# Moving 12 q segments into the z stage and 9 v tiles into the o stage of a hybrid Mamba-2 / mLSTM layer

### What is the reference?

```python
u = rmsnorm(h, norm1_w) @ w_in                       # K = 2048
z, xBC, dt_raw, q, k, v, i_raw, f_raw, o_raw = jnp.split(u, IN_SPLITS, axis=-1)
...
y_seg, S = ssd_scan(xs, dt, A, Bm, Cm, S, L)         # 32 heads, state 64 x 128 each
h_seg, C, n, m = mlstm_scan(q, k, v, ig, lf, C, n, m, L)   # 8 heads, qk 128, v 256
y_ssd = rmsnorm((y_ssd + D * xs) * silu(z), ssd_norm_w)
y_ml = sigmoid(o_raw) * rmsnorm(h_ml, ml_norm_w)
h = h + concat([y_ssd, y_ml]) @ w_out
h = h + (silu(gate) * val) @ w_down                  # conv feed-forward, 5632 wide
```

### What was edited?

Segments 0 to 11 of q (heads 0 to 3, four weight units) become main steps of the z stage, behind its 40 tiles. Tiles 31 to 39 of v (the last block of 512 columns but for its first tile) become main steps of the o stage, ahead of its 40 tiles. In each block of v the sample's tile comes first. The moved pieces use the two PSUM banks and the staging buffers of the stage that takes them in, and ScalarE issues their stores. The side lists stay as they are and are spread over the new main lists.

```diff
+QK_SEGS, QZ, VO = 48, 12, 31
+V_ORDER = [9] + list(range(9))
-Z_STEPS = merge(halves("z", 40),
+Z_STEPS = merge(halves("z", 40) + halves("qk", QZ),
...
-QKV_STEPS = merge([("qk", n, h) for n in range(QK_SEGS) for h in range(2)] + halves("v", 40), QKV_SIDE)
+QKV_STEPS = merge([("qk", n, h) for n in range(QZ, QK_SEGS) for h in range(2)] + halves("v", VO), QKV_SIDE)
-O_STEPS = merge(halves("o", 40),
+O_STEPS = merge([("v", n, h) for n in range(VO, 40) for h in range(2)] + halves("o", 40),
...
+            def qk_seg(n, hf, b):
+
+                hh, sg = n // 3, n % 3
+                kind, k = ("q", hh) if hh < 8 else ("k", hh - 8)
+                o, w_ = QKSEG[sg]
+                if hf == 0 and sg == 0:
+                    unit(kind, k)
+                w = ring[SLOT[kind, k]]
+                for kc in range(8 * hf, 8 * hf + 8):
+                    m = e.matmul(bank(b)[:, 0:w_], lhsT=w[:, kc * 128:kc * 128 + 128], rhs=xnT[:, kc, 3 + o:3 + o + w_], start=kc == 0, stop=kc == 15)
...
+                elif st[0] == "qk":
+                    n, hf = st[1:]
+                    if hf == 0:
+                        e.wait_ge(s_act, at["z_ev", 38 + n] if n < 2 else at["qk_ev", n - 2])
+                    qk_seg(n, hf, n % 2)
...
+                elif st[0] == "v":
+                    n, hf = st[1:]
+                    c = V_ORDER[n % 10]
+                    if hf == 0 and n >= VO + 2:
+                        e.wait_ge(s_act, at["v_ev", n - 2])
+                    tok_tile("v", 3, xnT, 3 + OT[c], LT[c], bank((n - VO) % 2), False, n == 39, range(8 * hf, 8 * hf + 8))
...
+                    v = vb(zst_base + 2048 * (m % 4), 512)[:, 0:w_]
+                    e.activation(out=v, in_=bank(n % 2)[:, 0:w_], func=AF.Copy).then_inc(s_act, act("qk_ev", n))
+                    own()
+                    e.dma_start(out=qks[hh // 8, :, hh % 8, o:o + w_], in_=v).then_inc(s_zst[m % 4], n_zst[m % 4]("z_st", m))
...
+                    e.activation(out=v[0:LT[c], :], in_=bank(t % 2)[0:LT[c], :], func=AF.Copy).then_inc(s_act, act("v_ev", n))
+                    own()
+                    for r0, r1 in cut(LT[c]):
+                        e.dma_start(out=vsp[c, r0:r1, 1536:2048], in_=v[r0:r1, :]).then_inc(s_ob[t % 5], n_ob[t % 5]("ob_st", t))
```

More of the change, by code:

```diff
@@ L120, in halves @@
     return [(kind, i, h) for i in range(n) for h in range(2)]
-Z_STEPS = merge(halves("z", 40),
+QK_SEGS, QZ, VO = 48, 12, 31
+V_ORDER = [9] + list(range(9))
+QLAST = QK_SEGS - QZ + VO - 1
+Z_STEPS = merge(halves("z", 40) + halves("qk", QZ),
                 [("sl", 0), ("sl", 1), ("sxt", 0), ("sxt", 1), ("sbt",), ("sp", 0, 0), ("sp", 0, 1)] +
@@ L162 @@
 QKV_SIDE += [("rest",)] * 4
-QK_SEGS = 48
-QKV_STEPS = merge([("qk", n, h) for n in range(QK_SEGS) for h in range(2)] + halves("v", 40), QKV_SIDE)
-O_STEPS = merge(halves("o", 40),
+QKV_STEPS = merge([("qk", n, h) for n in range(QZ, QK_SEGS) for h in range(2)] + halves("v", VO), QKV_SIDE)
+O_STEPS = merge([("v", n, h) for n in range(VO, 40) for h in range(2)] + halves("o", 40),
                 [("ml", 9), ("cl", 0), ("cl", 1), ("kt", 9), ("kq", 9, 0), ("kq", 9, 1), ("sn0",), ("mp", 0, 0), ("mp", 0, 1)] +
@@ L658, in bt @@
                 m.then_inc(s_pe, pe("btr", c))
+            def qk_seg(n, hf, b):
[7 more added lines that the diff above has]
+                    m = e.matmul(bank(b)[:, 0:w_], lhsT=w[:, kc * 128:kc * 128 + 128], rhs=xnT[:, kc, 3 + o:3 + o + w_], start=kc == 0, stop=kc == 15)
+                if hf:
+                    m.then_inc(s_pe, pe("qk", n))
+                    if sg == 2:
+                        at["w_used", (kind, k)] = pe.n
             for st in Z_STEPS:
@@ L699, in pe_prog @@
                     n, hf = st[1:]
-                    hh, sg = n // 3, n % 3
-                    kind, k = ("q", hh) if hh < 8 else ("k", hh - 8)
-                    o, w_ = QKSEG[sg]
                     if hf == 0:
[L704 to L714, removed]
+                        e.wait_ge(s_act, at["qk_ev", max(n - 3, QZ - 1)])
+                    qk_seg(n, hf, n % 3)
                 elif st[0] == "v":
                     n, hf = st[1:]
-                    cbk, c = n // 10, n % 10
+                    cbk, c = n // 10, V_ORDER[n % 10]
                     if hf == 0:
                         e.wait_ge(s_act, at["v_ev", n - 3] if n >= 3 else at["qk_ev", QK_SEGS - 3 + n])
-                    tok_tile("v", cbk, xnT, 3 + OT[c], LT[c], bank(n % 3), c == 0, c == 9, range(8 * hf, 8 * hf + 8))
+                    tok_tile("v", cbk, xnT, 3 + OT[c], LT[c], bank(n % 3), n % 10 == 0, n % 10 == 9, range(8 * hf, 8 * hf + 8))
                     if hf:
@@ L801, in pe_prog @@
                     m.then_inc(s_pe, pe("yt", c, hf))
-            e.wait_ge(s_act, at["v_ev", 39])
+            e.wait_ge(s_act, at["v_ev", VO - 1])
             e.wait_ge(s_act, at["ygT", 8, 1])
@@ L824, in pe_prog @@
                     cbk, c = n // 10, n % 10
-                    if hf == 0 and n >= 2:
-                        e.wait_ge(s_act, at["o_ev", n - 2])
-                    tok_tile("o", cbk, xnT, 3 + OT[c], LT[c], bank(n % 2), c == 0, c == 9, range(8 * hf, 8 * hf + 8))
+                    if hf == 0:
+                        e.wait_ge(s_act, at["o_ev", n - 2] if n >= 2 else at["v_ev", 38 + n])
+                    tok_tile("o", cbk, xnT, 3 + OT[c], LT[c], bank((40 - VO + n) % 2), c == 0, c == 9, range(8 * hf, 8 * hf + 8))
                     if hf:
                         at["o", n] = pe.n
+                elif st[0] == "v":
[4 more added lines that the diff above has]
+                    tok_tile("v", 3, xnT, 3 + OT[c], LT[c], bank((n - VO) % 2), False, n == 39, range(8 * hf, 8 * hf + 8))
+                    if hf:
+                        at["v", n] = pe.n
                 elif st[0] == "kt":
@@ L1161, in act_prog @@
                         e.dma_start(out=zsp[n % 10, r0:r1, n // 10 * 512:n // 10 * 512 + 512], in_=stg[n % 4][r0:r1, :]).then_inc(s_zst[n % 4], n_zst[n % 4]("z_st", n))
+                elif st[0] == "qk" and st[2]:
+                    n = st[1]
+                    m, (o, w_), hh = 40 + n, QKSEG[n % 3], n // 3
+                    e.wait_ge(s_pe, at["qk", n])
+                    e.wait_ge(s_zst[m % 4], at["z_st", m - 4])
+                    v = vb(zst_base + 2048 * (m % 4), 512)[:, 0:w_]
+                    e.activation(out=v, in_=bank(n % 2)[:, 0:w_], func=AF.Copy).then_inc(s_act, act("qk_ev", n))
+                    own()
+                    e.dma_start(out=qks[hh // 8, :, hh % 8, o:o + w_], in_=v).then_inc(s_zst[m % 4], n_zst[m % 4]("z_st", m))
                 elif st[0] == "sxt":
@@ L1173, in act_prog @@
             for i in range(4):
-                e.wait_ge(s_zst[i], at["z_st", 36 + i])
+                e.wait_ge(s_zst[i], at["z_st", 36 + QZ + i])
             for i in range(3):
@@ L1182, in act_prog @@
                         continue
-                    m = n if st[0] == "qk" else QK_SEGS + n
+                    m = n - QZ if st[0] == "qk" else QK_SEGS - QZ + n
                     e.wait_ge(s_pe, at[st[0], n])
@@ L1190, in act_prog @@
                     else:
-                        L = LT[n % 10]
+                        L = LT[V_ORDER[n % 10]]
                         e.activation(out=qst[m % 3][0:L, :], in_=bank(n % 3)[0:L, :], func=AF.Copy).then_inc(s_act, act("v_ev", n))
@@ L1238, in og_store @@
             def og_store(n):
+                t = 40 - VO + n
                 e.wait_ge(s_dve, at["og", n])
                 for r0, r1 in cut(LT[n % 10]):
-                    e.dma_start(out=ogs[n % 10, r0:r1, n // 10 * 512:n // 10 * 512 + 512], in_=ob[n % 5][r0:r1, :]).then_inc(s_ob[n % 5], n_ob[n % 5]("og_st", n))
+                    e.dma_start(out=ogs[n % 10, r0:r1, n // 10 * 512:n // 10 * 512 + 512], in_=ob[t % 5][r0:r1, :]).then_inc(s_ob[t % 5], n_ob[t % 5]("ob_st", t))
             e.wait_ge(s_dve, at["ybf", 8])
@@ L1248, in act_prog @@
                     L = LT[n % 10]
+                    t = 40 - VO + n
                     e.wait_ge(s_pe, at["o", n])
-                    if n >= 5:
-                        e.wait_ge(s_ob[n % 5], at["og_st", n - 5])
-                    e.activation(out=ob[n % 5][0:L, :], in_=bank(n % 2)[0:L, :], func=AF.Tanh, scale=0.5).then_inc(s_act, act("o_ev", n))
+                    e.wait_ge(s_ob[t % 5], at["ob_st", t - 5])
+                    e.activation(out=ob[t % 5][0:L, :], in_=bank(t % 2)[0:L, :], func=AF.Tanh, scale=0.5).then_inc(s_act, act("o_ev", n))
                     if n >= 2:
                         og_store(n - 2)
+                elif st[0] == "v" and st[2]:
+                    n, t = st[1], st[1] - VO
+                    c = V_ORDER[n % 10]
+                    v = ob[t % 5].bitcast(BF16)[:, 0:512]
+                    e.wait_ge(s_pe, at["v", n])
+                    if t >= 5:
+                        e.wait_ge(s_ob[t % 5], at["ob_st", t - 5])
```

(11 more changed lines are left out.)

### Where does the old version spend its time?

The page is one execution under the profiler, slowest core; times in us unless marked ns, Lnnn a source line. Parts: engine busy times, 40 slices in busy tenths (PEclk is TensorE's granted clock), DMA queues, the critical chain, the costliest instruction groups (busy, mean ns, idle before and its releaser), DMA issues.

```text
span 3153.3 us, 44891 instructions; the slowest of 8 cores (3119.1 to 3153.3 us)
## 1 busy us (share of the span) xinstructions
PE 2714.4 (86%) x16788; PEld 1577.3 (50%) x16943; DVE 1489.4 (47%) x1870; ACT 961.4 (30%) x1932; POOL 155.4 (5%) x298
## 2 busy tenths in 40 slices
PE   5987797899777889968867778999999999999994
PEld 5444465455344556535434454445555555456662
DVE  5552255555334665544425453356666666611114
ACT  2341232354224555523333332222222222200000
POOL 0000000000000000000000000000000000000000
PEclk9998997899898999989988999999999999999997
DMA  7331254337995333458987676844344434244443
GB/s 183 52 69 27 63 116 76 73 66 142 242 227 127 83 84 83 87 132 206 215 221 176 166 181 154 190 105 73 71 71 72 73 71 71 39 107 92 99 86 133
DMA packets 132835, 362.92 MB, mean 115 GB/s; under 512 B 33648, under 2 KB 50680, under 8 KB 129674
## 3 DMA queue, kind: packets, MB, share of 16 engines
q0 software_dynamic: 42048, 152.37, 29.3%
q1 hardware_dynamic: 79918, 188.76, 20.8%
q10 hardware_dynamic: 10656, 18.91, 2.4%
HBM read 417.88 MB, written 94.46 MB: 162 GB/s over the span
## 4 chain that ended last, share of the span: by engine, by line
PE 70%; DMA 15%; DVE 7%; issue 3%; ACT 2%; SPq 2%; DVEq 0%; ACTq 0%
PE ps L487 35%; PE ps L498 13%; PE ps L979 11%; DMA s_ssd<-arena 5%; DMA s_C<-arena 4%; DVE arena L1359 4%; PE ps L710 3%; DVE arena L1362 2%; PE ps L880 2%; DMA arena<-vsp 2%; DMA arena<-xpre 1%; SPq L1987 1%; PE ps L477 1%; DMA hms<-arena 1%; SPq L1985 1%
## 5 line engine op out<-in xcount | busy, mean ns | idle before, releaser
L487 PE MATMUL ps<-arena 128*128 128x512 bf16 (+3 forms) x6681 | 1113.8, 325 | 28.7 <-DVE arena L1576 9.6
L487 PEld LDWEIGHTS ps<-arena 128*128 128x128 bf16 x6816 | 570.3, 98 | 571.9 <-issue 31.1
L498 PE MATMUL ps<-arena 128*114 128x512 bf16 (+2 forms) x2775 | 667.5, 393 | 18.0 <-ACT arena L1044 8.2
L1362 DVE SCALAR_TENSOR_TENSOR arena<-arena,pps 128x1184 f32<-128x1184 f32 (+5 forms) x309 | 436.7, 1417 | 311.5 <-ACT arena L1339 82.4
L498 PEld LDWEIGHTS ps<-arena 128*114 128x114 bf16 (+2 forms) x2784 | 367.2, 135 | 256.1 <-issue 52.8
L1359 DVE TENSOR_TENSOR arena<-arena 114x456 bf16<-114x456 f32 (+12 forms) x367 | 354.3, 988 | 272.6 <-ACT arena L1171 110.0
L979 PE MATMUL ps<-arena 128*128 128x384 bf16 x2112 | 346.3, 328 | 8.3 <-DVE arena L1359 8.3
L1359 DVE TENSOR_TENSOR arena<-arena,ps 128x384 f32<-128x384 f32 (+4 forms) x185 | 158.2, 869 | 405.7 <-PE ps L979 263.4
L1895 POOL DMA_DIRECT2D arena<-wu x290 | 153.9, 532 | 2929.5 <-PE ps L487 1174.3
L1359 DVE TENSOR_TENSOR arena<-ps,arena 128x1026 f32<-128x1026 f32 (+3 forms) x224 | 174.4, 811 | 253.3 <-PE ps L487 65.7
L979 PEld LDWEIGHTS ps<-arena 128*128 128x128 bf16 x2112 | 207.5, 98 | 147.0 <-issue 11.7
(11 more groups left out here) (233 smaller groups left out, 1873.6 us busy)
## 6 DMA issues: line engine op xcount, KB each, us to landing
arena<-wu POOLq DMA_DIRECT2D x290, 512.0 KB, 6.2
arena<-st_ssd SPq DMA_DIRECT2D x32, 512.0 KB, 8.7
s_ssd<-arena SPq DMA_DIRECT2D x32, 512.0 KB, 12.3
arena<-st_C SPq DMA_DIRECT2D x32, 512.0 KB, 8.7
s_C<-arena SPq DMA_DIRECT2D x32, 512.0 KB, 10.6
arena<-xres SPq DMA_DIRECT2D x16, 577.0 KB, 9.4
h1s<-arena SPq DMA_DIRECT2D x16, 577.0 KB, 8.6
arena<-h1s SPq DMA_DIRECT2D x16, 577.0 KB, 6.7
```

What stands on the lines that cost most here:

```text
L487: m = e.matmul(bank(b0 + si)[:, 0:n], lhsT=w[:, kc * 128:kc * 128 + 128], rhs=src[:, kc, o:o + n], start=kc == 0, stop=kc == KC - 1)
L498: m = e.matmul(out[0:L, :], lhsT=src[:, kc, off:off + L], rhs=w[:, (kc % 4) * 512:(kc % 4) * 512 + 512], start=kc == 0, stop=kc == KC - 1)
L1362: return e.scalar_tensor_tensor(out=out, in0=a, scalar=s, in1=b, op0=op0, op1=op1).then_inc(s_dve, dve(*ev))
```

### What were the times without the change?

| what | before |
|---|---|
| median of 3 runs | 3148.7 us (3144.66 to 3151.4) |
| the profiled execution | 3154.89 us, span of the slowest core 3153.3 us |
| spans of the eight cores | 3119.1 to 3153.3 us |
| TensorE matmul / VectorE / ScalarE busy | 86% / 47% / 30% of the span |
| z stage, last matmul of each block of ten tiles | near 771, 827, 883 and 942 us |
| qkv stage | from about 965 to 1378 us, v from 1182 us |
| o stage, last matmul of each block of ten tiles | near 1448, 1508, 1566 and 1629 us |
| weight units requested near the ends of stages | four at 937 to 943 us, four at 1375 to 1378 us, four at 1626 to 1629 us |

### Faster or slower?

The kernel now needs 0.61% more time.

The changed kernel took 3170.2 us (median of 12 runs) beside 3153.1 us (12 runs of the kernel before on the same chips). The ratio is 1.0061, with a 95% interval of 1.0037 to 1.0085: it is 12 to 27 us slower.

What follows compares the result with a forecast made beforehand. It took DMA to bound the z and o stages, TensorE and the side chain the qkv stage. 3148.7 - 33 + 15 + 12 gave 3143 us, set to 3139 us as the side chain may shrink more; range 3116 to 3160.

Steps and rivals of the forecast that it cites:

- the z and o stages are bound by transfers: Z and o stages: bound by DMA, share 0.98 and 1.04, with TensorE busy 30 to 32 us in 40.
- 15 us were forecast for z: Z stage: three more weight units of k before its end, 10 us, and 1.2 MB of q stores, about 5 us.
- 12 for o: O stage: four weight units of o, 13 us partly absorbed, and 1.05 MB of v stores, 4 us; some 12 us.
- the 33 us expected back from the qkv stage: Qkv stage: with 62.6 us of matmuls taken away, ten chunks shorten from 422 to 389 us.
- its own slope: Qkv stage: 7.3 us less of main halves shortens a chunk by only 3.5 us, since side-chain waits show instead.
- The strongest way to the other side: Side chain already sets qkv: 20 us back, DMA-bound stages pay 32 us in full, 3161 us; chance of slower 0.22.

### Why was the prediction wrong?

The kernel was forecast at 3139 us, some 10 us faster, and got 0.61% slower (0.37 to 0.85%), about 19 us.

What held: that the z and o stages are bound by transfers, and that what comes into them is paid for. 15 us were forecast for z and 12 for o; measured were 18.5 and 4.5 us on the mean of the cores. That the sum, 23 us, comes near the 27 forecast is in part luck, since one was too low and the other too high. With most matmuls of the moved q segments left out, the z stage stayed at 244 us (242 with them, 223 before), so it is the weight units (three more, as forecast) and the stores that lengthen it. The Trainium skill, "DMA: Bandwidth & Descriptors", section "Issuing engines are not separate DMA queues", says that transfers issued by ScalarE, SyncE and GpSimd run on the same 16 engines. The trace agrees: the new stores are issued by ScalarE, the weights by GpSimd and the states by SyncE, and the stage kept its 227 to 230 GB/s and took longer.

What failed is one term of the sum, the 33 us expected back from the qkv stage. It was worked out from how the length of a chunk of the SSD depends on the time of the matmuls beside it, and gave chunks of 37.5 us beside q and k and 40.5 us beside v. Two chunks followed in the trace measured 39.7 and 42.9 us, eight in a row 41.9 us each (42.2 before), and the stage gave 8.4 us. The estimate also went beyond its own slope (3.5 us of chunk for 7.3 us of matmuls), by which the chunks come to 38.2 and 40.8 us and the gain to some 28 us; that is the small part of the miss. The step took the side steps to be as well hidden as before and only the amount of matmuls to change. But the steps are spread by count: with 21 pieces gone there are 134 places for 343 dependent side steps in place of 176, so that steps that wait for one another through ScalarE and VectorE stand side by side, and TensorE, which takes its list in order, waits between them. Between 985 and 1375 us its longer waits rose from 42 to 84 us.

The main cause of the outcome is that 42 of 176 places for main steps went with the matmuls, and two runs show it from either side. With the remaining matmuls of the changed kernel cut into 176 steps, so that the order of the side steps is that of the kernel before, the qkv stage fell from 406.8 to 385.6 us, and the kernel took 0.9993 of the time before (0.9973 to 1.0013). There the stage gives 29.6 us, nearly the 33 us of the forecast. And with 66 us of matmuls thinned out of the kernel before, in unchanged order, its stage fell by 27 us, from 415 to 388 us. The reverse run agrees: with 63 us of matmuls put back into the changed kernel, but in the 134 places, its stage took 448 us, 33 us more than before with the same amount.

Even with the order put right the change brings nothing: 29.6 us gained, about as much paid in the two other stages (20.7 and 6.7 us in that run, beside the profile of the kernel before). The change moves matmuls out of the stage that has DMA to spare into the two that have none.

The strongest way to the other side had been named (20 us back and 32 us paid, 3161 us), but its reason was another one: a chain that takes a fixed time. Had it been so, the matmuls put back would have been free, and they cost 41 us; a finer cut of the same work would have changed nothing, and it gave 21 us.

What stays open is why the stage with its proper order gives 30 us and not 63. The rows give an estimate. All waits of TensorE between 985 and 1375 us sum to 42 us before, 86 in the changed kernel and 71 in the one with 176 steps. The mean matmul of the v tiles rose in the same stretch from 390 to 402 ns in the changed kernel and to 397 in the one with 176 steps, that of the q and k segments from 335 to 342 and 344 ns. Over the 496 and 576 matmuls left, that is some 10 and 9 us. So 63 us of matmuls less 44 us of waits and 10 us of slower matmuls leave 9 us (8.4 measured), and 63 less 29 and 9 leave 25 us (29.6 measured). The slower matmuls cost both kernels alike and don't tell them apart; the waits do. This is a rough account: the stretch leaves out some 20 us of the changed stage, and each kernel is read on its slowest core. Leaving out most of the D * x term on VectorE gave 18 us in the kernel before and 20 us in the changed one, so in both a dependent chain is in the path for part of the stage. Which of its operations would have to become shorter to bring back the rest was not run.

### What carries over to other kernels?

Where dependent side work is spread among main steps by count, taking main steps away also takes away the places that hide its latency. Before moving filler out of such a stage, count the side steps for each main step (here 1.95 before, 2.6 after), and cut what remains finer so that the ratio stays; here that brought 21 us. It doesn't bring everything back: the stage gave 30 us for 63 us of matmuls. And look at what the moved work brings with it: matmuls fitted into the idle time of TensorE, but their weights and results had no room in stages whose DMA engines were full.

### What did the runs show of the hardware?

TensorE was granted a lower clock in the qkv stage of the changed kernel. In the stretch from 1040 to 1080 us it was 0.96 before and 0.88 in the changed kernel; from 985 to 1375 us it was 0.96 before, 0.92 in the changed kernel, and 0.93 with its work cut into 176 steps. With the matmuls put back in 134 places it was 0.93 (985 to 1425 us), in the kernel before with thinned matmuls 0.93 (985 to 1350 us). TensorE waited more than before in all of these; the order of the steps alone, with 21 us of the stage, moved the clock by 0.01.

The chain shows single places. In the changed kernel a half of v took twice its time behind a wait of 4.2 us for VectorE, as at 1.2 GHz in place of 2.4 (start, duration, what).

```profile
1239.51 3.42 PE ps L501 x8
...
1254.45 1.73 PE ps L501 x8
```

The kernel before has such a half too, shortly behind a wait of 2.5 us.

```profile
1311.02 3.38 PE ps L498 x8
...
1314.79 1.75 PE ps L498 x8
```

The Trainium skill, "TensorE: Matmul & The Clock Gate", section "Loop structure matters more than you think", says that matmuls run cold where a long wait for a transfer stands between every two of them. Slow matmuls behind a wait are seen here too, for waits on VectorE and not on a transfer, but that the wait is their reason was not tested. In the z stage the opposite came about: the moved matmuls raised its clock from 0.87 to 0.93, and since the stage waits for transfers that was worth nothing.
